# Query and key projections in units of 512 moving columns made of two weight blocks

**Trace summary.** The page is one execution under the profiler, slowest core; times in us unless marked ns, Lnnn a source line. Parts: engine busy times, 40 slices in busy tenths (PEclk is TensorE's granted clock), DMA queues, the critical chain, the costliest instruction groups (busy, mean ns, idle before and its releaser), DMA issues.

```text
span 1707.8 us, 28257 instructions
## 1 busy us (share of the span) xinstructions
PE 1643.0 (96%) x11778; PEld 1485.8 (87%) x11778; DVE 994.2 (58%) x1533; ACT 777.6 (46%) x1038; POOL 328.2 (19%) x317
## 2 busy tenths in 40 slices
PE   6999999999998999999999899789999999999996
PEld 5999989999998998988999788678888888888885
DVE  5312412167773443223565433668998898988985
ACT  6222211133333333233410222357778887888874
POOL 0000311100011112210101400003423333333332
PEclk9999999999998999999999999889999999999999
DMA  6312422312133333465943433599999999999992
GB/s 196 123 67 105 172 94 96 124 58 100 55 138 107 100 98 98 129 197 160 301 165 114 127 111 123 213 358 367 370 383 382 383 389 382 396 386 384 386 380 51
DMA packets 127427, 357.18 MB, mean 209 GB/s; under 512 B 24689, under 2 KB 84657, under 8 KB 102178
## 3 DMA queue, kind: packets, MB, share of 16 engines
q1 hardware_dynamic: 103346, 308.32, 48.9%
q0 software_dynamic: 23952, 47.03, 9.2%
HBM read 321.51 MB, written 85.30 MB: 238 GB/s over the span
## 4 chain that ended last, share of the span: by engine, by line
PE 93%; DVE 3%; DMA 2%; ACT 1%; issue 1%; POOL 0%; POOLq 0%; SPq 0%; DVEq 0%; ACTq 0%
PE ps L828 15%; PE ps L829 14%; PE ps L830 14%; PE ps L1241 7%; PE ps L1243 7%; PE ps L1242 7%; PE ps L1266 3%; PE ps L1265 3%; PE ps L1264 3%; PE ps L1148 2%; PE ps L1230 2%; PE ps L1150 2%; PE ps L1149 2%; PE ps L977 2%; PE ps L986 1%; PE ps L903 1%
## 5 line engine op out<-in xcount | busy, mean ns | idle before, releaser
L828 PE MATMUL ps<-part,part 128*128 128x256 f32 (+2 forms) x1784 | 556.7, 312 | 10.4 <-DVE part L1878 6.1
L829 PE MATMUL ps<-part,part 128*128 128x256 f32 (+2 forms) x1784 | 542.8, 304 | 0.0
L830 PE MATMUL ps<-part,part 128*128 128x256 f32 (+2 forms) x1784 | 542.7, 304 | 0.0
L2096 DVE TENSOR_TENSOR part<-part,part 128x2048 fp32r<-128x2048 f32 x192 | 439.5, 2291 | 61.3 <-ACT part L1527 59.4
L1527 ACT ACTIVATE part<-part 128x2048 fp32r<-128x2048 f32 x192 | 368.3, 1919 | 122.9 <-PE ps L1243 84.1
L828 PEld LDWEIGHTS ps<-part,part 128*128 128x128 f32 x1784 | 341.4, 191 | 16.7 <-DVE part L1878 7.7
L829 PEld LDWEIGHTS ps<-part,part 128*128 128x128 f32 x1784 | 341.8, 192 | 0.0
L830 PEld LDWEIGHTS ps<-part,part 128*128 128x128 f32 x1784 | 341.3, 191 | 0.0
L1241 PE MATMUL ps<-part,part 128*128 128x512 f32 x512 | 203.8, 398 | 2.8 <-DVE part L2105 2.4
L1243 PE MATMUL ps<-part,part 128*128 128x512 f32 x512 | 200.7, 392 | 0.0
L1242 PE MATMUL ps<-part,part 128*128 128x512 f32 x512 | 200.3, 391 | 0.0
(11 more groups left out here) (229 smaller groups left out, 2030.0 us busy)
## 6 DMA issues: line engine op xcount, KB each, us to landing
part<-w_gate SPq DMA_DIRECT2D x64, 1024.0 KB, 9.8
part<-w_up SPq DMA_DIRECT2D x64, 1024.0 KB, 9.4
part<-w_down SPq DMA_DIRECT2D x64, 1024.0 KB, 9.8
part<-w_in SPq DMA_DIRECT2D x25, 1024.0 KB, 5.5
part<-x_prompt SPq DMA_DIRECT2D x16, 512.0 KB, 4.5
gate_scratch<-part POOLq DMA_DIRECT2D x32, 192.0 KB, 2.7
part<-gate_scratch SPq DMA_DIRECT2D x4, 1088.0 KB, 8.0
out_sample_k_w<-cache_k_w SPq DMA_DIRECT2D x8, 512.0 KB
```

What stands on the lines that cost most here:

```text
L828: mm(out, lhs[0](k), rhs[0](k), start=(k == 0), stop=False)
L829: mm(out, lhs[0](k), rhs[1](k), start=False, stop=False)
L830: last = mm(out, lhs[1](k), rhs[0](k), start=False, stop=(k == n - 1))
L2096: tt(elo[:, off % NSPL, :], eraw[(6 * b + off) % NRAW], ehi[:, off % NSPL, :].bitcast(F32), ALU.subtract)\
```

**Old kernel.**

| | before |
|---|---|
| time, median of 3 runs | 1715.12 us (1714.98 to 1715.44) |
| profiled execution, its time | 1709.57 us |
| profiled execution, its span | 1707.8 us |
| PE (TensorE matmul) busy | 1643.0 us, 96% of the span |
| DVE (VectorE) busy | 994.2 us, 58% |
| ACT (ScalarE) busy | 777.6 us, 46% |
| stretch 365 to 480 us, inside the q and k units | PE 115.00, DVE 86.44, ACT 41.49 us busy, granted clock 1.00 |
| stretch 510 to 520 us, behind them | PE 7.06, DVE 2.90, ACT 0.66 us busy, granted clock 0.83 |

**Task.**

```python
xn = RMSNorm(x)                       # 1088 tokens x 1024
z  = xn @ w_in                        # columns = [u | v | q | k | v_attn | gate_a | gate_b]
qh = rope(rmsnorm(q.reshape(shp), q_g), pos)   # q, k: 3 head groups x 4 heads x 64 = 768 columns each
kh = rope(rmsnorm(k.reshape(shp), k_g), pos)
# then: dilated attention per head group, chunked spatial gating (branch A),
# merge with the sigmoid gates, w_out, and a mixture of 32 SwiGLU experts (top 2)
```

**Change tried.** The six q and k blocks are taken in three pairs: (q0, q1), (q2, k0), (k1, k2). A unit is one tile of a pair: 24 matmuls with 512 moving columns, 256 of each block, written into a whole bank of PSUM; there are 27 units. The two blocks of a pair lie apart: the odd-numbered one in the old slot, the even-numbered one in a new place, which is free until the attention starts; the moving operand has two segments. Square, sum, root, norm and the transposes go on by halves of 256 columns; a half `k` is transposed behind the unit `i` with `2*i - 3 = k` or `2*i - 2 = k`. The splits of the blocks of the next pair come after the units of tiles 1 and 4 of a pair (the first pair's in the last u block). The rotary step's scratch moves into another buffer, and later users of two PSUM banks change places.

```diff
     AFTER_W = lay.at
+    weights_r = nc.alloc_sbuf_tensor_at("weights_r", [P, NA - SLOT0], F32R, offset=ARENA + 4 * SLOT0)[:, :].tensor
+
+    def one_block(at):
+
+        return bass.AP(weights_r, at - SLOT0, [[NA - SLOT0, P], [WB, KT], [1, WB]])
+
+    def two_blocks(at, apart):
+
+        return bass.AP(weights_r, at - SLOT0, [[NA - SLOT0, P], [apart, 2], [1, WB]])
...
     sq = [l3.take(GW) for _ in range(2)]
-    rt = [[l3.take(NH, 16) for _ in range(2)] for _ in range(2)]
-
-    la = Lay(AFTER_QK)
+    AFTER_QN = l3.at
+    PAIR = [AFTER_QN + 2 * WSLOT, AFTER_QN]
+    assert AFTER_QN + 4 * WSLOT <= NA
+    assert PAIR[0] >= l1.at + TILES * D + 6 * 3 * P
+
+    la = Lay(AFTER_QN)
     ob = [la.take(NH, HD + 2) for _ in range(4)]
     vg = [la.take(2, GW) for _ in range(2)]
     Eb = [la.take(NH, 2 * P) for _ in range(2)]
     Pt = [la.take(NH * 2, P) for _ in range(2)]
     sgs = [la.take(3 * P) for _ in range(3)]
     AFTER_SG = la.at
-    assert l3.at <= la.at
...
+    QK0, NPAIR = 11, NG
+    PAIR_SLOT = {QK0 + m: (m // 2) % 2 for m in range(2 * NG)}
+    PRIOR = {QK0 + 2: QK0 - 1, QK0 + 4: QK0, QK0 + 5: QK0, QK0 + 6: QK0 + 2, QK0 + 7: QK0 + 4}
+
     def wslot(n):
...
             return wraw.rearrange("p (k c) -> p k c", c=D), wbh, wbl
-        slot = (NWIN + PA.index(n)) % 2 if n > NWIN else n % 2
+        if n in PAIR_SLOT:
+            at = PAIR[PAIR_SLOT[n]] if n % 2 == 0 else SLOT0 + 2 * PAIR_SLOT[n] * WSLOT
+            return wraw.rearrange("p (k c) -> p k c", c=WB), one_block(at), one_block(at + WSLOT)
+        slot = (NWIN + PA.index(n)) % 2 if n > NWIN else (n + (n < 11)) % 2
         hi, lo = (w[slot].rearrange("p (k c) -> p k c", c=WB) for w in (whi, wlo))
...
     for n, (kind, _) in enumerate(blocks):
-        if kind in ("v", "va", "q", "k"):
+        if kind in ("v", "va"):
             units += [(n, t) for t in range(TILES)]
+        elif kind in ("q", "k"):
+            units += [(n, t) for t in range(TILES if (n - QK0) % 2 == 0 else 0)]
         else:
             units += [(n, ct, c) for ct in range(2) for c in range(3)] if kind == "u" else \
                 [(n, ct, c) for c in range(3) for ct in range(2)]
     readers, freed = [], {"act": 0, "dve": 0}
     for un in units:
         eng_ = "dve" if blocks[un[0]][0] in ("q", "k") else "act"
-        freed[eng_] += 1
+        freed[eng_] += 2 if eng_ == "dve" else 1
         readers.append((eng_, freed[eng_]))
     freed_u0 = 7 * TILES
     freed_g0 = 7 * TILES + 3 * AG
     last_unit = {un[0]: i + 1 for i, un in enumerate(units)}
+
+    def next_split(n, i):
+
+        if n < QK0 - 1:
+            return n + 1 if i == (4 if blocks[n][0] in ("v", "va") else 2) else None
+        if n == QK0 - 1:
+            return {1: QK0, 4: QK0 + 1}.get(i)
+        return {1: n + 2, 4: n + 3 if n < QK0 + 4 else None}.get(i)
...
     vst_n = store_counts(NG * TILES, 4, lambda i: 1 + kept(i // TILES, i % TILES))
-    kst = store_counts(2 * NG * TILES, 4, lambda i: int(i >= NG * TILES and kept(i // TILES - NG, i % TILES)))
+
+    def qk_half(k):
+
+        i, half = divmod(k, 2)
+        return 2 * (i // TILES) + half, i % TILES
+
+    def k_store(k):
+
+        m, t = qk_half(k)
+        return m >= NG and kept(m - NG, t)
+
+    kst = store_counts(2 * NG * TILES, 4, lambda k: int(k_store(k)))
...
+        def pair_unit(n, t):
+            p = PAIR_SLOT[n]
+            if t == 0:
+                pe.wait_ge(s("w_split"), n + 2)
+            b = claim()
+            c0 = col0(t)
+            at = [SLOT0 + (2 * p + j) * WSLOT for j in range(2)]
+            three(bank(b).rearrange("p (h c) -> p h c", c=WB), [lambda k, v=v: v[:, k, c0:c0 + P] for v in xT],
+                  [lambda k, j=j: two_blocks(at[j] + WB * k, PAIR[p] + j * WSLOT - at[j]) for j in range(2)], KT)\
+                .then_inc(s("unit_mm"), 1)
+
         def feat_unit(n, ct, c, src=None, dst=None, nk=KT):
...
-        qk = [(n, t) for n in range(11, 17) for t in range(TILES)]
+        qk = [(n, t) for n in range(QK0, QK0 + 2 * NG, 2) for t in range(TILES)]
...
         for i, (n, t) in enumerate(qk):
-            tok_unit(n, t)
-            if i >= 3:
-                qk_transposes(i - 3)
-        for i in range(len(qk) - 3, len(qk)):
-            qk_transposes(i)
+            pair_unit(n, t)
+            for k in (2 * i - 3, 2 * i - 2):
+                if k >= 0:
+                    qk_transposes(k)
+        for k in range(2 * len(qk) - 3, 2 * len(qk)):
+            qk_transposes(k)
         def gate_mm(g_):
             if g_ < 2:
-                pe.wait_ge(s("freed_dve"), 2 * NG * TILES - 3 + g_)
+                pe.wait_ge(s("freed_dve"), 2 * NG * TILES - (6, 0)[g_])
             else:
                 pe.wait_ge(s("freed_act"), freed_g0 + g_ - 1)
             n, ct, c = units[GU0 + g_]
-            feat_unit(n, ct, c, dst=bank(1 + g_ % 2, CHUNK[c][1])).then_inc(s("unit_mm"), 1)
+            feat_unit(n, ct, c, dst=bank(2 - g_ % 2, CHUNK[c][1])).then_inc(s("unit_mm"), 1)
...
                 act.wait_ge(s("a_mm"), 6 * (n - PB))
+            elif n == QK0 + 1:
+                for j in range(4):
+                    act.wait_ge(s(f"v_st{j}"), 16 * vst_n[-1][j])
+            elif n == QK0 + 3:
+                for j in range(3):
+                    act.wait_ge(s(f"a_st{j}"), 16 * AG)
             elif n >= 2:
-                act.wait_ge(s("unit_mm"), last_unit[n - 2])
+                act.wait_ge(s("unit_mm"), last_unit[PRIOR.get(n, n - 2)])
             act_(hi, raw, ACT.Copy).then_inc(s("w_hi"), 1)
...
             act.wait_ge(s("qk_tr"), k + 1)
-            g, t = divmod(k, TILES)
+            g, t = qk_half(k)
             src = ps[:, 4 + k % 2, 0:GW].rearrange("p (a b) -> p a b", b=P)
...
             elif kind in ("q", "k"):
-                k = seen["qk"]
-                seen["qk"] += 1
-                if k == 0:
-                    act.wait_ge(s("a_ready"), 3 * AG)
-                if k >= 2:
-                    act.wait_ge(s("ss_ready"), k - 1)
-                act_(sq[k % 2], bank(i % 4, WB), ACT.Square).then_inc(s("sq_ready"), 1)
-                act.wait_ge(s("ss_ready"), k + 1)
-                act_(stat[:, 2 + k % 2, :], stat[:, k % 2, :], ACT.Sqrt, bias=eps, scale=1.0 / HD).then_inc(s("sd_ready"), 1)
-                if k >= 3:
-                    qk_evac(k - 3)
+                for half in range(2):
+                    k = seen["qk"]
+                    seen["qk"] += 1
+                    if k == 0:
+                        act.wait_ge(s("a_ready"), 3 * AG)
+                    if k >= 2:
+                        act.wait_ge(s("ss_ready"), k - 1)
+                    act_(sq[k % 2], bank(i % 4)[:, WB * half:WB * half + WB], ACT.Square).then_inc(s("sq_ready"), 1)
+                    act.wait_ge(s("ss_ready"), k + 1)
+                    act_(stat[:, 2 + k % 2, :], stat[:, k % 2, :], ACT.Sqrt, bias=eps, scale=1.0 / HD).then_inc(s("sd_ready"), 1)
+                    if k >= 3:
+                        qk_evac(k - 3)
             else:
                 k, w = seen["g"], CHUNK[un[2]][1]
                 seen["g"] += 1
                 if k >= 3:
                     act.wait_ge(s(f"sg_st{k % 3}"), 16 * (k // 3))
-                act_(sgs[k % 3][:, 0:w], bank(1 + k % 2, w), ACT.Tanh, scale=0.5).then_inc(s("freed_act"), 1)
-
-        def mid(n):
-            return 4 if blocks[n][0] in ("v", "va", "q", "k") else 2
+                act_(sgs[k % 3][:, 0:w], bank(2 - k % 2, w), ACT.Tanh, scale=0.5).then_inc(s("freed_act"), 1)
...
                 evac(i)
-            if i - at == mid(un[0]) and un[0] + 1 < NWIN:
-                w_hi(un[0] + 1)
+            if next_split(un[0], i - at) is not None:
+                w_hi(next_split(un[0], i - at))
         for j in range(6 * TILES - 3, 6 * TILES):
             qk_evac(j)
-        for j in range(4):
-            act.wait_ge(s(f"v_st{j}"), 16 * vst_n[-1][j])
...
                     dve.wait_ge(s(f"k_st{k % 4}"), 16 * kst[k - 4][k % 4])
-            ins = tt(out, bank(i % 4, WB).rearrange("p (h d) -> p h d", d=HD),
+            ins = tt(out, bank(i % 4)[:, WB * (k % 2):WB * (k % 2) + WB].rearrange("p (h d) -> p h d", d=HD),
                      stat[:, 4 + k % 2, :].unsqueeze(2).to_broadcast([P, NH, HD]), ALU.mult).then_inc(s("freed_dve"), 1)
             dve.wait_ge(s("freed_dve"), k + 1)
-            own.then_wait(tt(out, out, qg[:, k // (3 * TILES):k // (3 * TILES) + 1, :].to_broadcast([P, NH, HD]), ALU.mult))
+            own.then_wait(tt(out, out, qg[:, m // NG:m // NG + 1, :].to_broadcast([P, NH, HD]), ALU.mult))
             a_, b_ = rt[k % 2]
...
                     gate(m - 1)
-                qk_sum(k)
-                if k:
-                    qk_norm(k - 1, i - 1)
-                k += 1
-            if i - at == (4 if kind in ("v", "va", "q", "k") else 2) and un[0] + 1 < NWIN:
-                w_lo(un[0] + 1)
+                for half in range(2):
+                    qk_sum(k)
+                    if k:
```

(20 more changed lines are left out.)

**After the run.** Change in run time: -0.35%.

The changed kernel takes 0.9965 of the time of the kernel before, 95% interval 0.9956 to 0.9973. Of the 1715.12 us this is 1709.1 us, 6.0 us less (4.6 to 7.5). The ten executions of the kernel before lie between 1708.86 and 1715.44 us, the ten of the changed one between 1703.75 and 1708.60. The profiled execution took 1706.60 us, its span is 1704.7 us (before: 1709.57 and 1707.8).

The account below looks back on a forecast made before the run. TensorE was taken to bound the kernel where the change acts. Terms of 10 - 5 - 2.2 gave some 3 us gained, so 1712 us was predicted, between 1707.5 and 1717.

Parts of the forecast that it names:

- a new unit takes 5.8 instead of 6.18 us, 10 us over 27 units: Query/key units on TensorE: 24 matmuls 5.45 us, four transposes 0.28, start 0.08; saves 27 x 0.38, about 10 us.
- each of five weight splits stalls TensorE by 1.0 us: Query/key units: VectorE's subtraction ends near 8.1 instead of 6.3, pushing the next norm past its transpose; five stalls, 5 us.
- 2.2 us more at the end: Behind the last unit: sum, norm, sum, norm, norm instead of sum, norm, norm, 2.2 us more before scores can begin.
- The feared other side: Splits and stage end: full 2.3 us stalls and a lowered clock eat 15 us, giving 1720 us; slower overall 0.15.

**Why the prediction came near, and which terms were off.**

The main cause of the gain is the moving width: a new unit of 24 matmuls with 512 columns takes 5.90 us where two old units of 256 took 6.18. With each unit computed again as two chains of 256 columns and all else of the change kept, the units took 166.1 us instead of 160.8, as long as in the kernel before (166.3), and the ratio to it was 1.0003 (0.9993 to 1.0013) instead of 0.9965 (0.9956 to 0.9973). The 6.0 us measured (4.6 to 7.5) stand against 5.6 us that the trace shows between the first of these units and the first scores of the sample tokens. The profiled executions end only 3.1 us apart, because 2.3 us were lost again in the last 730 us, where the code is the same (granted clock 0.97 against 0.98); the spans of the changed kernel's ten executions lie between 1701.9 and 1706.7 us.

The forecast was 1712 us, 3 us less, as 10 gained in the units, 5 lost behind weight splits and 2.2 lost at the end. The measured time lies within its range, and the direction and the kind of these three terms held. Two of their sizes were off, and one term was missing, so that the gain came out at twice the forecast.

- Step "a new unit takes 5.8 instead of 6.18 us, 10 us over 27 units": it measured 5.90, so 27 x 0.28 = 7.6 us. The distance from one matmul to the next was right (0.227 us); the four transposes and the start behind them were put at 0.36 us and measured 0.45, where two old units had paid 0.42. Only the matmuls became cheaper, not what stands between the units.
- Step "each of five weight splits stalls TensorE by 1.0 us": the new unit behind the first split took 0.6 us more than the others, those behind the other four 0.4 us more each (6.27 instead of 5.90 in the one shown). All five cost about 2.1 us, not 5, which agrees with the stage, 5.47 us shorter than before instead of 7.6. With the transposes half a unit later no unit was lengthened and all units together took 158.5 instead of 160.8 us, which shows that the mechanism, a transpose waiting for a norm that a split has delayed, was the right one. It was only mis-sized: the split measured delayed the next sum by 1.3 us (it began 1.94 instead of 0.62 us behind the transposes), not by the 1.8 forecast, and the longer unit left about 0.1 us more slack, an estimate from 5.90 against 5.8. A stall is a small difference of two long times, and its relative error is large.
- The two errors nearly cancel in the stage, 5 us forecast and 5.5 measured. That is luck: the gain was put 2.4 us too high and the stalls 2.9 us too high.
- Step "2.2 us more at the end": the last transposes came 6.97 instead of 4.79 us behind the first ones after the last unit, 2.18 more. This held. The feared other side, a clock lowered by this longer end, cost little: from the last transposes to the first scores it took 6.04 us, before 5.96. In other kernels with the longer end this way took up to 7.28 us, so a cost of about 1 us is not ruled out.
- The missing term is a side effect of a moved wait. The diff takes the wait on the value stores, the last of which was issued some 300 us earlier, away from ScalarE's path into the attention, and with it the load of the exponential's table (1.28 us) moved from behind VectorE's first maximum into idle time. TensorE's wait for the second block of scores fell from 4.52 to 3.16 us, and the granted clock of the 37 us behind it rose from 0.92 to 0.95. With the wait put back in the changed kernel, 2.5 us were lost up to the sample scores; with only the wait moved in the kernel before, 2.3 us were gained. The forecast had no term for this wait. In the trace this is what paid for the longer end; with the wait put back 3.1 of the 5.6 us were left (352.4 against 355.5 us up to the sample scores). Both are readings of single traces and not of repeated times.

So the account by the trace is 5.5 us from the units, 2.2 lost at the end, 2.3 from the table load and the higher clock behind it, 5.6 in all (355.5 to 349.9 us).

The Trainium skill (ScalarE: Activation LUTs, What ACT_TABLE_LOAD costs) gives about 1283 ns for the load, and the rows agree (1.28 us). It adds a drain of about 1380 ns; in this place the whole price in the wait was 4.52 - 3.16 = 1.36 us.

**What to carry to other kernels.**

Where TensorE sets the pace and each matmul pays a fixed part beside its columns, joining two blocks into one full-width matmul pays that part once, even if the blocks lie apart; here it was 13 ns of 120, for the matmul together with its load of weights. Then look at who delivers behind the wider unit: half the units means that results come in larger steps, so the slack of the consumers and the tail behind the last unit must be worked out anew. And read every wait that a diff moves: even one that is long satisfied can hold back what stands behind it, such as a table load.

**What the hardware showed unexpectedly.**

- A satisfied wait decided where a table load ran. Four waits on finished stores ahead of an activation kept its table load behind the data that the activation needs (load at 520.14 us, activation at 521.44); without them the load ran 7.3 us ahead of the activation (509.67 and 517.00). How the load and the waits are put in order was not looked into further.
- An idle time of TensorE shorter by 1.4 us went together with about another 1 us behind it. In the two kernels with the late load (before, and the changed one with the wait put back) the granted clock of the 37 us from the second block of scores on was 0.92. With the early load it was 0.95 in four kernels (the changed one, with the transposes later, with two chains of 256 columns, and the one before with only the wait moved) and 1.00 in the fifth, with the 512 columns split matmul by matmul.
- That fifth kernel shows that the idle time alone does not fix the clock. The gate matmuls of 384 columns between the last transposes and the first scores run first at 0.32 us from one to the next and then at 0.17, the two levels of 1.2 and 2.4 GHz, in all seven kernels. In the fifth they stayed at the lower level longer, so that the first scores came 7.28 instead of 6.04 us behind the last transposes, and from the second scores on it was 1.5 us faster than the changed kernel. So where the clock rises moves by over 1 us from trace to trace, and the 1 us above rests on single traces.
